# Convolution input stored by position in the stride, and the gate columns projected together with the key and value columns

## What was changed

Three things are changed.

1. `xcmp` is laid out as 8 planes, one for each place of a pair in the stride, of 322 columns each (`NW`). ACT's copies scatter the columns over the planes (two neighbours of a plane are written 8 columns apart in time, and two successive columns land 322 fp32 apart), and the matmuls of `windows` read 321 neighbouring columns.
2. The 24 gate columns lie right behind the 768 kv columns in `w_in`, so the three kv chunks become 264 columns wide (3 x 264 = 792), and `gates_chunk` and its ring chunk go. A ring slot grows from 2048 to 2112 columns. ACT copies 264, 264 and 240 columns out of PSUM and then, from the last chunk, takes five sigmoids of 24 columns. The bank of a last-chunk tile is marked free by its sigmoid, not by its copy, since the later mark replaces the earlier one.
3. The arena shrinks from 29952 to 29824 columns to make room for the ring.

```diff
+KVC = 264
+NW = XCMP // 8
...
-        ring = sb("ring", [P, NSLOT, 8 * 256])
+        SLOT = KD * KVC
+        ring = sb("ring", [P, NSLOT, SLOT])
...
-        xcmp = new(2 * XCMP).rearrange("p (v n) -> p v n", v=2)
+        xcmp = new(2 * XCMP).rearrange("p (v i w) -> p v i w", v=2, i=8)
...
-        chunks = [("xr", i) for i in range(7)] + [("kv", i) for i in range(3)] + [("gates", 0)]
+        chunks = [("xr", i) for i in range(7)] + [("kv", i) for i in range(3)]
...
-                    eng.dma_start(dst, kp(a["w_in"][0], C_KV + 256 * c[1], 256))\
+                    eng.dma_start(slot(c, KVC), kp(a["w_in"][0], C_KV + KVC * c[1], KVC))\
...
-                            mm(ps[0:m, 0:256], x[:, k, t * P:t * P + m], w[:, k, :], start=(k == 0 and i == 0), stop=last)\
+                            mm(ps[0:m, 0:KVC], x[:, k, t * P:t * P + m], w[:, k, :], start=(k == 0 and i == 0), stop=last)\
...
             head_sums("kks", 0, 3)
-            gates_chunk()
             q_chunk(0)
...
-                xv = xcmp[:, v, :].rearrange("p (w i) -> p w i", i=8)
-                        mm(pss[m][:, 0:NWIN], slot(c)[:, l % 8, m * P:(m + 1) * P], xv[:, l // 8:l // 8 + NWIN, l % 8], start=(l == 0), stop=(l == 15))\
+                        mm(pss[m][:, 0:NWIN], slot(c)[:, l % 8, m * P:(m + 1) * P], xcmp[:, v, l % 8, l // 8:l // 8 + NWIN], start=(l == 0), stop=(l == 15))\
...
-                    eng.activation(zkv[0:m, t, c * 256:(c + 1) * 256], bank(f"kv{c}_{t}")[0:m, 0:256], ACT.Copy)\
+                    n = min(KVC, KV - c * KVC)
+                    eng.activation(zkv[0:m, t, c * KVC:c * KVC + n], bank(f"kv{c}_{t}")[0:m, 0:n], ACT.Copy)\
                         .then_inc(ac.done, ac.tick(("free", f"kv{c}_{t}"), "zkv"))
+                if c == 2:
+                    for t in range(QT + 1):
+                        m = P if t < QT else NB
+                        eng.activation(gate[0:m, t, :], bank(f"kv{c}_{t}")[0:m, KV - c * KVC:KVC], ACT.Sigmoid)\
+                            .then_inc(ac.done, ac.tick(("free", f"kv{c}_{t}"), "gates"))
...
-                        eng.activation(xcmp[:, v, col0:col0 + n], bank(f"pair{v}{g}{s0}")[:, 0:n], ACT.Copy)\
+                        w0 = (g * PAIR_SEQ + s0 * P) // 8
+                        eng.activation(xcmp[:, v, :, w0:w0 + n // 8].rearrange("p i w -> p w i"), bank(f"pair{v}{g}{s0}")[:, 0:n].rearrange("p (w i) -> p w i", i=8), ACT.Copy)\
```

More of the change, by code:

```diff
@@ L152, in build @@
         sq = sb("sq", [P, 2, NT])
-        ARENA = 29952
+        ARENA = 29824
         arena = sb("arena", [P, ARENA])
@@ L368, in _ @@
                 if kind == "kv":
-                    eng.dma_start(dst, kp(a["w_in"][0], C_KV + 256 * c[1], 256))\
-                        .then_inc(sem(key), sp.landed(key, mark))
-                elif kind == "gates":
-                    eng.dma_start(dst[:, :, 0:GATES], kp(a["w_in"][0], C_GATE, GATES))\
+                    eng.dma_start(slot(c, KVC), kp(a["w_in"][0], C_KV + KVC * c[1], KVC))\
                         .then_inc(sem(key), sp.landed(key, mark))
@@ L771, in kv_chunk @@
                 _, w1_, w2_ = split_parts(("kv", c))
-                w1_, w2_ = (w.rearrange("p (k n) -> p k n", n=256) for w in (w1_, w2_))
+                w1_, w2_ = (w.rearrange("p (k n) -> p k n", n=KVC) for w in (w1_, w2_))
                 for t in range(QT + 1):
@@ L781, in kv_chunk @@
                                 names.append(("used", ("kv", c)))
-                            mm(ps[0:m, 0:256], x[:, k, t * P:t * P + m], w[:, k, :], start=(k == 0 and i == 0), stop=last)\
+                            mm(ps[0:m, 0:KVC], x[:, k, t * P:t * P + m], w[:, k, :], start=(k == 0 and i == 0), stop=last)\
                                 .then_inc(pe.done, pe.tick(*names))
-            def gates_chunk():
-                eng.wait_ge(*at(("got", ("gates", 0))))
-                w = slot(("gates", 0))
-                ps = open_("gates_p")
-                for t in range(QT + 1):
-                    m = P if t < QT else NB
-                    for k in range(KD):
-                        for i, x in enumerate((early_x_hi, x_lo)):
-                            last = t == QT and k == KD - 1 and i == 1
-                            mm(ps[0:m, t * GATES:(t + 1) * GATES], x[:, k, t * P:t * P + m].bitcast(F32), w[:, k, 0:GATES], start=(k == 0 and i == 0), stop=(k == KD - 1 and i == 1))\
-                                .then_inc(pe.done, pe.tick(*(["gates_p", ("used", ("gates", 0))] if last else [])))
             def q_chunk(c):
@@ L1466, in _ @@
             store_factors(3)
-            eng.wait_ge(*at("gates_p"))
-            ps = bank("gates_p")
-            eng.activation(gate[:, 0:QT, :], ps[:, 0:QT * GATES].rearrange("p (t n) -> p t n", t=QT), ACT.Sigmoid)\
-                .then_inc(ac.done, ac.tick())
-            eng.activation(gate[0:NB, QT, :], ps[0:NB, QT * GATES:(QT + 1) * GATES], ACT.Sigmoid)\
-                .then_inc(ac.done, ac.tick("gates", ("free", "gates_p")))
             hi_of_chunk(("q", 1))
```

18 lines of the change are left out of this document (9 added, 9 removed).

## The computation

```python
z = h @ lp['w_in']                      # columns: 512 q | 512 kv | 256 window kv | 24 gates | 1792 rwkv
q, kv_new, kw_new, gl, xr = jnp.split(z, [c1, c2, c3, c4], axis=-1)
gates = jax.nn.sigmoid(gl)              # three gates for each of 8 heads

def compress(rows, pe, w1, b1, w2, b2): # rows: past cache and new rows, for k and for v
    k1 = w1.reshape(CMP_BLOCK, hd, CMP_HIDDEN)          # block of 32 positions, 256 hidden
    hcv = lax.conv_general_dilated(xw, k1, (CMP_STRIDE,), 'VALID', ...)   # stride 16
    hcv = jax.nn.gelu(hcv + (pe.reshape(-1) @ w1 + b1))
    return hcv @ w2 + b2
```

## Where the time went without the edit

| what | value |
|---|---|
| median of 3 runs | 1333.9 us (1333.75 to 1334.63) |
| the profiled execution | 1344.98 us, span 1343.3 us |
| granted TensorE clock, mean | 0.906 |
| PE busy | 1237.5 us, 92% of the span |
| DVE busy | 581.7 us, 43% |
| ACT busy | 388.5 us, 29% |
| PE in the chain that ended last | 82% |
| L891, the convolution | 128 records, 74.2 us busy |
| L795, the gates | 160 records, from 186.4 us to 212.1 us |

### One profiled run, no edit

One profiled execution on the slowest core, in us unless ns is written; L12 is line 12 of the kernel. 1 busy time (PEld: TensorE's weight loads), 2 busy tenths in 40 slices (PEclk: granted clock), 3 DMA queues, 4 the chain that ended last, 5 costly groups with the idle time before them and its releaser, 6 DMA issues.

```text
span 1343.3 us, 20595 instructions
## 1 busy us (share of the span) xinstructions
PE 1237.5 (92%) x8796; PEld 1085.7 (81%) x8796; DVE 581.7 (43%) x948; ACT 388.5 (29%) x707; POOL 197.8 (15%) x268
## 2 busy tenths in 40 slices
PE   5899999899879889999999959899999999999697
PEld 4898899543755568788879739799999999999596
DVE  3757760523156764343434293533232332222533
ACT  3433430312235652121212221432222221111531
POOL 8776520610000010030003000000000000000000
PEclk8898988999657998879978679899999999999899
DMA  7323362410070010000000102132222222233011
GB/s 202 90 70 99 125 185 68 141 52 0 0 220 1 1 46 1 1 1 1 1 1 1 37 0 80 62 95 94 92 83 85 89 94 87 88 104 102 32 63 65
DMA packets 82143, 89.34 MB, mean 67 GB/s; under 512 B 13182, under 2 KB 76868, under 8 KB 80644
## 3 DMA queue, kind: packets, MB, share of 16 engines
q1 hardware_dynamic: 74832, 65.12, 16.1%
q0 software_dynamic: 5872, 16.49, 3.9%
q10 hardware_dynamic: 1348, 6.42, 1.2%
HBM read 78.72 MB, written 11.37 MB: 67 GB/s over the span
## 4 chain that ended last, share of the span: by engine, by line
PE 82%; DVE 12%; ACT 2%; issue 1%; POOL 1%; DMA 1%; ACTq 0%; DVEq 0%; POOLq 0%
PE psum L749 41%; PE psum L891 6%; PE psum L697 4%; PE psum L1159 3%; PE psum L1152 3%; PE psum L782 3%; PE psum L1135 3%; PE psum L795 2%; PE psum L728 2%; PE psum L1103 2%; PE psum L1001 1%; PE psum L1204 1%; PE psum L1202 1%; PE psum L1047 1%; PE psum L988 1%
## 5 line engine op out<-in xcount | busy, mean ns | idle before, releaser
L749 PE MATMUL psum<-x_hi,w_hi 128*128 128x260 f32 x960 | 273.8, 285 | 13.0 <-DVE x_lo L1777 7.2
L749 PE MATMUL psum<-x_lo,w_hi 128*128 128x260 f32 x960 | 273.6, 285 | 0.0
L749 PE MATMUL psum<-x_hi,w_lo 128*128 128x260 f32 x960 | 272.6, 284 | 0.0
L749 PEld LDWEIGHTS psum<-x_hi,w_hi 128*128 128x128 f32 x960 | 182.3, 190 | 14.0 <-DVE x_lo L1777 7.6
L749 PEld LDWEIGHTS psum<-x_hi,w_lo 128*128 128x128 f32 x960 | 182.6, 190 | 0.0
L749 PEld LDWEIGHTS psum<-x_lo,w_hi 128*128 128x128 f32 x960 | 182.5, 190 | 0.1
L1770 DVE TENSOR_TENSOR w_lo<-ring,w_hi 128x2048 fp32r<-128x2048 f32 (+1 forms) x42 | 94.1, 2240 | 188.0 <-ACT w_hi L1329 188.0
L1329 ACT ACTIVATE w_hi<-ring 128x2048 fp32r<-128x2048 f32 (+1 forms) x42 | 78.4, 1867 | 118.3 <-PE psum L749 118.3
L749 PE MATMUL psum<-act_hi,w_hi 128*128 128x260 f32 x352 | 99.5, 283 | 0.0
L749 PE MATMUL psum<-act_hi,w_lo 128*128 128x260 f32 x352 | 99.5, 283 | 0.0
L749 PE MATMUL psum<-act_lo,w_hi 128*128 128x260 f32 x352 | 99.3, 282 | 0.0
(11 more groups left out here) (382 smaller groups left out, 2303.6 us busy)
## 6 DMA issues: line engine op xcount, KB each, us to landing
ring<-in_w_gate SPq DMA_DIRECT2D x11, 1024.0 KB, 5.4
ring<-in_w_up SPq DMA_DIRECT2D x11, 1024.0 KB, 5.2
ring<-in_w_down SPq DMA_DIRECT2D x8, 1024.0 KB, 5.0
ring<-in_w_in SPq DMA_DIRECT2D x14, 512.0 KB, 5.2
rwkv_factors<-arena ACTq DMA_DIRECT2D x4, 1024.0 KB, 7.6
ring<-in_cmp_w SPq DMA_DIRECT2D x4, 1024.0 KB, 5.6
arena<-rwkv_factors SPq DMA_DIRECT2D x4, 1024.0 KB, 8.1
ring<-in_w_ple_gate SPq DMA_DIRECT2D x4, 1024.0 KB, 5.0
```

What stands on the lines that cost most here:

```text
L749: mm(pss[h][:, 0:hi - lo], w[:, k, j * P:(j + 1) * P], x[:, k0 + k, lo:hi], start=(start and k == 0 and i == 0), stop=(stop and last))\
```

## Expected

TensorE was taken to bound both touched stretches, with ACT entering only after the second convolution. Terms summed to -50.5 us from the profiled 1345.0, giving 1294.5; less 11.1 for the median, 1283.4 us, range 1276 to 1300.

## Measured

The edit saved 2.9% of the run time.

The changed kernel takes **1297.0 us** (median of 4 executions, 1293.06 to 1301.11); the kernel before took 1334.27 us beside it (4 executions, 1333.75 to 1338.8). The ratio is 0.9714, with a 95% interval from 0.9675 to 0.9752. It is faster by 37 us; the prediction had 1283.4 us, 51 us faster. 1297.0 lies inside its range (1276 to 1300) and outside the likeliest case's own (1277 to 1289).

What follows compares the result with a forecast made beforehand.

Steps and rivals of the forecast that it cites:

- likeliest case: Whole kernel: all terms as worked out, 1283.4 us, own range 1277 to 1289; chance 59%.
- bank wait: Before the first q chunk: TensorE waits 3.3 us for a bank freed only after the last kv chunk's first sigmoid.
- copies into `xcmp`: Twelve ACT copies ahead of the convolution: scattered writes taken to cost 0, with 7 us kept for the range.
- convolution and what follows, to `gel1`: From first convolution's start T: records 0.271 us, ACT and DVE delay the second gelu to T + 48.6; gain 31.0 us.
- clock behind the lull: After TensorE's wait behind the second convolution: lower clock costs 2 us, at most 7.
- weight loads hide: In each convolution record: loading 128 weight columns overlaps, leaving 0.271 us; rival without overlap 0.49 us, total 1301, chance 6%.
- The rival that would have made the kernel slower: kv matmuls of 264 columns fall to fp32 pace: +118 us, a time of 1400; chance 3%.
- L1500 above 0.8 us: Copies into the convolution input: a 512-column copy passing 0.8 us, instead of near 0.58, would show the prediction wrong.
- the one of slow copies: Copies into the convolution input: scattered writes lose the factor 2.13, adding 6.9 us, total 1290; chance 13%.
- from profile to median: Last step: the median was put 11.1 us under the profiled execution, as before, taking 1294.5 to 1283.4.
- the late factors: Before the second q chunk: DVE's last factors and remainder end at 201.4, TensorE arrives at 202.8; hidden, 1.4 us spare.
- E3: ACT's exponentials ahead of DVE's last factors: forecast to move from 191.83 to 193.9, 2.1 us later.

Runs made afterwards that it cites:

- after_again: The changed kernel, unchanged, executed and profiled again; 1296.81 us, ratio 0.9686.
- planes_only: The kernel before with only the convolution input stored in planes (layout, copies and reads), gates left where they were; 1314.17 us, ratio 0.9817.
- gates_only: The changed kernel with the convolution input laid out and read in its old order, at a step of eight columns; 1326.61 us, ratio 0.9864.
- cache_early: The changed kernel with copies reading PSUM strided and writing neighbouring columns, and cached rows normalised ahead of new keys and queries; 1278.65 us, ratio 0.9548.
- combined: The changed kernel with strided-read copies, ACT's last-chunk copies and sigmoids ahead of the key-norm roots, and cached rows normalised early; 1281.44 us, ratio 0.9549.
- before_again: The kernel before, unchanged, profiled a second time; 1333.9 us in one execution with its profile.

## Afterwards

### Why the prediction was right, and where it was wrong

Term by term, profile against profile (us):

| term | predicted | measured |
|---|---|---|
| gates' 160 records | -25.5 | -25.5 (23.1 us in before's other profile) |
| kv matmuls of 264 columns, 360 | +1.2 | +1.2 (14.57 / 120 against 14.16 / 120) |
| bank wait | +3.3 | +3.3 |
| first q chunk's clock | -0.5 | -0.7 (11.7 us; +1.8 in `after_again`) |
| wait before the second q chunk | 0 | +1.3 |
| copies into `xcmp` | 0 | +3.2 |
| convolution and what follows, to `gel1` | -31.0 | -31.2 |
| clock behind the lull | +2.0 | +1.0 |
| in no term: ahead of the second q chunk's end, and behind the decode scores | 0 | -1.2 and -0.9 |
| sum | -50.5 | -49.5 |

That the sum is within 1 us is in part luck: two terms that were put at nothing cost 4.5 us, and five small ones, two of them in no term at all, went the other way by 3.5.

**Right.** The reading of the earlier trace rows that the step of eight columns makes the convolution's pace: 0.271 us forecast, 0.270 measured, and `planes_only` and `gates_only` show the layout to be the cause. That weight loads hide. The bound behind the faster convolution, `gel1` at T + 48.6 forecast and T + 48.46 measured, and its owner, ACT's and DVE's work on the caches, which `cache_early` confirmed by moving it. The wait ahead of `second_layer(1)`, about 7 us by the forecast, came in two parts of 5.6 and 1.5. The bank wait, with its engine, its place and its length. The rival that would have made the kernel slower, kv matmuls falling to the fp32 pace at 264 columns, has no trace: they take 14.57 / 120 = 0.121 us.

**Wrong: the copies.** "I take 0, since 11 ns is within what such rows scatter" was the step. The row was right, and I set it aside. L1553's 11 ns over 8 columns are 1.4 ns a column; measured were 1.03 to 1.16. The rival had it at +6.9 us, as the copies' own growth; it was 5.4 us, of which 3.2 reached TensorE. The prediction named L1500 above 0.8 us as a sign that it is wrong, and it measured 1.11: of its cases it was not the likeliest (59%) that came about but the one of slow copies (13%, 1290 us), with half of its price on the path. The range held because it took in both, and by luck: the median lies 7 us above that rival too, for a reason that the range had no term for (from profile to median, below). The small row was the only one with the property in question, and it deserved the value.

**Wrong: the late factors.** The prediction followed `E3`, the exponentials, to 193.9, with 1.4 us to spare. `E3` was ready at 193.3. But DVE writes into the buffer that the third store still reads, and the change moves that store too, from 186.63 to 189.33: ACT issues it behind the table load and at the start of the first sigmoid that were put in. The list of what is moved had to include the ACT queue's store, with the time until it lands: 5.6 us before, and 6.1 to 9.2 in the profiles behind, at a DMA share of 0.90 to 1.03. The sum lost 1.3 us by it here; in `combined` it cost 2.0.

**Wrong, and the whole distance of the forecast: from profile to median.** The step that failed is "The median of the runs lies 11.1 us under the profiled execution; taking the same distance, 1283.4." That distance is no property of the profiler. In the second group the profiled execution of before itself took 1333.9, and an unprofiled one 1344.65. It was one draw from 16 us of spread against the median of three others. For the same reason the prediction's "About 0.2% (2.7 us)" for what can be told from no change was too small: it rests on three executions within 0.9 us. A forecast with half of the 11.1 us taken off would have been about 1289; the profile's own answer, 1294.5, was the better one.

The size of the change is open to the same doubt. By the first two profiles it is -49.5 us, by the means over 36 and 10 executions -42.1 plus or minus 2.6. The touched stretch alone gives -48.4 in the first pair of profiles and -46.4 as the mean over two of each. So of the 50.5 us forecast some 4 to 8 are not in the mean. The terms that were mis-sized, 3.2 and 1.3 us, don't explain that, since the profiles hold them already. It is for the most part the draw: before's first profile was a long execution of its kernel, by 11.1 us against `before_again`, of which 2.5 are in the gates themselves and 4.6 in the untouched stretch. A part of it may be the q chunk behind the lull, 11.7 us in the first profile of after and 14.24 in `after_again`; that share was read off and not isolated.

### What to carry to other kernels

Give a convolution in fp32 on TensorE columns that lie next to each other or at most 8 bytes apart (a step of 16 bytes doubled the price here), and put the reordering into the copy out of PSUM, as a strided read of PSUM and not as a scattered write. When an engine gets faster, list for its follower not only the arithmetic that moves but the stores in the same queue, and who writes next into the buffer they read. And before a median and a profile are set off against each other, ask how far executions of one kernel differ: a mean over few says as much as a profile, and a term of a few us is read from its stretch of the trace, not from the total.

### What the runs showed of the hardware that I had not expected

- ACT writes to SBUF at a step of 1288 bytes at 1.03 to 1.16 ns a column more than neighbouring ones (1112 against 583 ns for 512 columns), yet reads PSUM at a step of 32 bytes for nothing (588 ns).
- TensorE's fp32 reads of 321 columns cost nearly the same at steps of 4 and 8 columns (0.567 and 0.577 us a record) and 5% at 2 (0.283 against 0.270): there is a threshold between 2 and 4 columns, and no slope behind it.
- Executions of one program on one core differ by 16 us in 1340 (1333.45 to 1349.46). Over the same matmuls of two kernels the granted clock was 0.96 in one profile and 0.74 to 0.85 in the other.
- An idle time of about 3.3 us of TensorE is followed in one execution by the full clock (1.00, 11.7 us for 96 matmuls) and in another of the same kernel by 0.64 (14.24 us).
- A store of 1 MB issued by ACT took 5.6 us to land in one place of the kernel before and 9.2 in the same place of `combined`, beside a DMA share of 0.9 to 1.03.
